# A two-layer decoder step: three program blocks become one, output weight tiles and own tokens load early, and the first attention scores sit inside the state products

### Which function is being tuned?

```python
def layer0(x, ...):
    h = rms_norm(x, g_norm)
    fq, fk, fv, ff, fg, rq, rk, rv, rg = _split(h @ w_in, EVEN_COLS)
    fq, fk = rms_norm(fq, g_q), rms_norm(fk, g_k)
    logf = log_sigmoid(ff + b_f)
    c = cumsum(logf)                                   # over the tokens
    s = fq @ fk.T * HEAD_DIM ** -0.5 + c[q] - c[k]     # causal
    o_fox = softmax(s) @ fv                            # 8 heads of 64
    S = sum over tokens of decay * rope(rk) x rv       # retention state, 8 heads of 64 x 128
    o_ret = intra-chunk part + rope(rq) @ S * decay
    m = concat(o_fox * silu(fg), layer_norm(o_ret) * silu(rg))
    return x + m @ w_out                               # 1536 -> 1024

def layer1(x, ...):
    u, v, gate = split(rms_norm(x, g_norm) @ w_in)     # 3 x 2048
    v = layer_norm(gelu(v))
    sv = tril(w_spatial[g]) @ v + b_spatial            # inside chunks of 128
    return x + (gelu(u) * sv * silu(gate)) @ w_out     # 2048 -> 1024
```

### What does the change do?

The three blocks become one: each part returns its functions per engine, and these run one after another. What the ends of blocks ordered is now written out as waits on banks, stores and counters. Of the eight output weight tiles of layer 0 (768 KB each), tiles 4 to 6 get places of their own, over buffers that only the end of layer 1 uses, and are loaded in `attend`, with tiles 2 and 3 of the ring. The own tokens for the residual are loaded in `attend` too. The scores of the first two heads stand before the last of eight groups of state products. In all scores the bias product takes 64 rows in place of 128, so that two heads' products use two halves of the rows. In `project` ScalarE squares the queries and keys ahead of the log forget values, and a scan replaces ten steps of a running sum. In layer 1 the squares are added on VectorE, and one matmul in place of eight sums them over the rows. The diff leaves out that the bodies are moved one level to the left.

```diff
+APART = (G_EO + 4, G_EO + 5, G_EO + 6)
-SLOTS_OF = [... else ((g - G_EO + 2) % SLOTS,) for g in range(len(GROUPS))]
+SLOTS_OF = [... else (SLOTS + APART.index(g),) if g in APART
+            else ((g - G_EO + 2 - sum(f < g for f in APART)) % SLOTS,) for g in range(len(GROUPS))]
...
+        def scores(pe, c):
+            heads = (2 * c, 2 * c + 1)
+            for odd, h in enumerate(heads):
+                banks.open(pe, ("s", h), 4 + 2 * odd)
+            for h in heads:
+                pe.matmul(banks.one(("s", h), 2 * BANK)[:, SEQ - P:SEQ], ident[:], causal[:], start=True,
+                          stop=False, skip_group_check=True)
+            for half in (1, 0):
+                cols = slice(BANK * half, BANK * half + BANK)
+                for odd, h in enumerate(heads):
+                    rows = slice(HD * odd, HD * odd + HD)
+                    pe.matmul(banks.one(("s", h), 2 * BANK)[:, cols], fq_own[rows, c, :], k_t[rows, c, cols],
+                              start=(half == 0), stop=False, skip_group_check=True)
+            for half in (1, 0):
+                cols = slice(BANK * half, BANK * half + BANK)
+                for odd, h in enumerate(heads):
+                    rows = slice(HD * odd, HD * odd + HD)
+                    mm = pe.matmul(banks.one(("s", h), 2 * BANK)[:, cols], sel[rows, h, :], bias[rows, cols],
+                                   start=False, stop=True, skip_group_check=True)
+                    if half == 0:
+                        mm.then_inc(banks.full(("s", h)), 1)
...
-        project(nc, a, S, tensors, e)
+        first = project(nc, a, S, tensors, e)
         e.m_t = sb("m_t", [P, KM, NO])
-        attend(nc, a, S, tensors, e)
-        finish(nc, a, S, tensors, e)
+        second = attend(nc, a, S, tensors, e)
+        third = finish(nc, a, S, tensors, e)
+        with nc.Block() as block:
+            @block.tensor
+            def _(pe):
+                first[0](pe)
+                second[0](pe)
+                third[0](pe)
...
# project, tensor: in the loop over the groups of state products
+                if k == KD - 2:
+                    pe.wait_ge(bias_ready, 6)
+                    pe.wait_ge(fq_ready, 4)
+                    pe.wait_ge(fk_ready, 3)
+                    banks.wait_read(pe, ("k_turned", NP - 1))
+                    e.scores(pe, 0)
# project, scalar
-                act.wait_ge(ab_ready, 1)
-                act_steps.did(act.activation(ab, ab, ACT.Exp))
-                act_steps.wait(act)
-                act.activation(ab, ab, ACT.Ln, bias=e.one[0:H, :]).then_inc(ln_ready, 1)
...
                 act.activation(qk_sq[:, 0], fq_t[:], ACT.Square).then_inc(qk_squared, 1)
                 act.activation(qk_sq[:, 1], fk_t[:], ACT.Square).then_inc(qk_squared, 1)
+            act.wait_ge(ab_ready, 1)
+            act_steps.did(act.activation(ab, ab, ACT.Exp))
+            act_steps.wait(act)
+            act.activation(ab, ab, ACT.Ln, bias=e.one[0:H, :]).then_inc(ln_ready, 1)
# project, vector
-                dve_steps.did(dve.tensor_copy(later_f[:, 0:SEQ - 1], log_f[:, 1:SEQ]))
                 dve_steps.did(dve.memset(later_f[:, SEQ - 1:SEQ], 0.0))
-                far = 1
-                while far < SEQ:
-                    dve_steps.wait(dve)
-                    dve_steps.did(dve.tensor_tensor(later_f[:, 0:SEQ - far], later_f[:, 0:SEQ - far],
-                                                    later_f[:, far:SEQ], ALU.add))
-                    far *= 2
+            later = log_f[:, SEQ - 1:0:-1]
+            dve_steps.did(dve.tensor_tensor_scan(later_f[:, SEQ - 2::-1], later, later, 0.0, ALU.add, ALU.min))
# attend, tensor
-                def scores(c):
...
-                    for h in heads:
-                        out = banks.one(("s", h), 2 * BANK)
-                        for half in range(2):
-                            cols = slice(BANK * half, BANK * half + BANK)
-                            pe.matmul(out[:, cols], e.sel[:, h, :], e.bias[:, cols], start=False, stop=(half == 0))
-                        pe.matmul(out[:, SEQ - P:SEQ], e.ident[:], e.causal[:], start=False, stop=True).then_inc(
-                            banks.full(("s", h)), 1)
...
-                scores(0)
                 own(G_RV, "rv", 0)
                 own(G_RV, "rv", 1)
...
+                    if n == 0:
+                        banks.wait_read(pe, ("g_t", KD - 1))
# attend, sync
+            banks.wait_written(sp, ("g_t", KD - 1))
                 for dst, name in constants:
                     sp.dma_start(dst[:], a[name]).then_inc(const_landed, 16)
...
-                for g in range(G_EO, G_EO + SLOTS):
+            for g in (G_EO, G_EO + 1):
                     e.load_weights(sp, g)
+            banks.wait_written(sp, ("v_nat_new", 1))
+            sp.wait_ge(q_ready, 2)
+            e.load_own(sp)
                 sp.wait_ge(e.stored, 16 * e.n_stored[0])
+            sp.wait_ge(o_normed, 3)
+            for g in APART[:2]:
+                e.load_weights(sp, g)
+            for g in (G_EO + 2, G_EO + 3, APART[2]):
+                e.load_weights(sp, g)
# attend, scalar
+            act.activation(e.warm[:], e.one[:], ACT.Exp)
+            banks.wait_written(act, ("g_t", KD - 1))
...
+                if c == 0:
+                    e.take_state_rows(KD - 1)
# finish
+        apart0, m2 = e.overlaid(ctx, [("weights_apart0", [P, KM * P])], [("m2", [P, KG, NO])])
+        apart1, v_nat = e.overlaid(ctx, [("weights_apart1", [P, KM * P])], [("mixed_v", [P, GW])])
+        apart2, y = e.overlaid(ctx, [("weights_apart2", [P, KM * P])], [("y", [P, KD, NO])])
...
+                pe.wait_ge(e.m_ready, H + 1)
...
-                    if i >= 2:
-                        sum_squares(i - 2)
-                sum_squares(KD - 2)
                 e.own_tile(pe, G_V, "v1", 0, h1, 4, h1_ready)
-                sum_squares(KD - 1)
+            banks.open(pe, "x1_ss", 4)
+            pe.wait_ge(x1_summed, 1)
+            pe.matmul(banks.one("x1_ss", NO), e.ones[:], x1_sum[:], start=True, stop=True).then_inc(banks.full("x1_ss"), 1)
...
-                sp.dma_start(x_own[:], a["x_own_t"]).then_inc(own_landed, 16)
-                sp.dma_start(g_odd[:], a["norm_odd_t"]).then_inc(own_landed, 16)
...
-                for g in range(G_EO + SLOTS, len(GROUPS)):
+            for g in range(APART[2] + 1, len(GROUPS)):
                     e.load_weights(sp, g)
```

More of the change, by code:

```diff
@@ new lines, in vector @@
+            dve.wait_ge(fox_landed, 32)
+            dve.wait_ge(cleared, 1)
+            dve.tensor_copy(e.sel[:], e.sel_in[:]).then_inc(bias_ready, 1)
+            dve_steps.wait(dve)
+            dve_steps.did(dve.scalar_tensor_tensor(later_f, later_f, 1.0 / SCALE, key_mask, ALU.mult, ALU.add))
+            dve_steps.wait(dve)
+            dve.tensor_copy(e.bias[0:H, :], later_f).then_inc(bias_ready, 1)
+            dve.tensor_copy(e.bias[HD:HD + H, :], later_f).then_inc(bias_ready, 1)
+            dve.wait_ge(bias_ready, 3)
@@ new lines, in vector @@
+            dve.tensor_tensor(e.bias[32:32 + H, :], later_f, e.bias[0:H, :].bitcast(F32), ALU.subtract).then_inc(
+                bias_ready, 1)
+            dve.wait_ge(bias_ready, 5)
+            dve.tensor_copy(e.bias[HD + 32:HD + 32 + H, :], e.bias[32:32 + H, :].bitcast(F32)).then_inc(bias_ready, 1)
+            for n in range(2):
+                banks.wait_read(dve, ("qk_ss", n))
+            dve_steps.did(dve.reciprocal(qk_rs, qk_rs))
+            dve_steps.wait(dve)
+            for odd in range(2):
+                rows = slice(HD * odd, HD * odd + HD)
+                dve.scalar_tensor_tensor(e.fq_own[rows, :, :], fq_t[rows, :, 0:P], g_q[rows], qk_rs[rows, 0, :, 0:P],
+                                         ALU.mult, ALU.mult).then_inc(fq_ready, 1)
+                dve.scalar_tensor_tensor(e.q_new[rows, :, DL * odd:DL * odd + DL], fq_t[rows, :, P:NO], g_q[rows],
+                                         qk_rs[rows, 0, :, P:NO], ALU.mult, ALU.mult).then_inc(fq_ready, 1)
@@ L903, in attend @@
         p_t = probs_t[1]
[L904 removed]
+        top, neg, total, inv = e.top, e.neg, e.total, e.inv
         index = e.index
@@ L1120, in _ @@
-                for c in range(HP):
-                    mm = pe.matmul(out[0:DL, SROWS * c:SROWS * c + SROWS], k_rot[:, c, P:NO], q_pad[:, c, :, P:NO],
-                                   start=(c == 0), stop=True, skip_group_check=True)
-                mm.then_inc(banks.full("scores_new"), 1)
-                own(G_RG + 1, "rg", 0)
-                for use in ("k_nat", "k_nat_new", ("v_nat", 0), ("v_nat", 1), ("v_nat_new", 0), ("v_nat_new", 1)):
-                    banks.wait_read(pe, use)
@@ L1196, in _ @@
-                own(G_RG + 1, "rg", 3)
-                out = e.single(pe, "neg_col")
-                pe.wait_ge(row_ready, 1)
-                pe.matmul(out[:, 0:1], row_neg[:], e.one[0:1, :], start=True, stop=True).then_inc(banks.full("neg_col"), 1)
```

(194 more changed lines are left out.)

2286 lines of the change are left out of this document (1075 added, 1211 removed).

### Where does the old version spend its time?

How to read it: one execution, slowest core, us unless ns; L and a number is a source line. 1 busy time by engine, 2 the same in 40 slices (tenths; PEclk the granted TensorE clock), 3 DMA queues, 4 the chain that set the end, 5 groups by cost and what they waited for, 6 DMA issues and landing times. The chain is left out here.

```text
span 532.0 us, 8944 instructions; the slowest of 8 cores (524.5 to 532.0 us)
## 1 busy us (share of the span) xinstructions
PE 498.2 (94%) x3809; PEld 437.7 (82%) x3809; DVE 254.5 (48%) x454; ACT 151.8 (29%) x257; POOL 21.1 (4%) x28
## 2 busy tenths in 40 slices
PE   2999999999999979989999799998789999999998
PEld 1788988888886958868889689784689999999997
DVE  3878654446236779515454452393113117635300
ACT  4742230051122881124234222433003112431100
POOL 0000000000000000020000410210000000000000
PEclk9999999999999979999999999899989999999999
DMA  7940080004003622048425999763488999865981
GB/s 209 334 128 0 15 299 24 1 1 159 0 1 114 206 86 73 22 145 257 170 78 158 299 323 285 244 239 120 100 269 310 289 290 304 277 248 195 307 301 57
DMA packets 19454, 92.28 MB, mean 173 GB/s; under 512 B 4008, under 2 KB 5680, under 8 KB 10968
## 3 DMA queue, kind: packets, MB, share of 16 engines
q1 hardware_dynamic: 17064, 74.81, 42.8%
q0 software_dynamic: 2352, 16.91, 10.1%
HBM read 90.07 MB, written 1.64 MB: 172 GB/s over the span
## 5 line engine op out<-in xcount | busy, mean ns | idle before, releaser
L211 PE MATMUL psum<-h,weights 128*128 128x132 f32 x768 | 87.7, 276 | 0.7 <-DVE normed L1787 0.7
L211 PEld LDWEIGHTS psum<-h,weights 128*128 128x128 f32 x768 | 86.9, 190 | 0.8 <-DVE normed L1787 0.8
L362 PE MATMUL psum<-w_high,h_high 128*128 128x512 f32 x168 | 68.3, 406 | 11.5 <-DVE w_low_v L711 11.5
L211 PE MATMUL psum<-h_own,weights 128*128 128x132 f32 x640 | 76.5, 278 | 1.9 <-ACT fv_t L550 0.6
L211 PEld LDWEIGHTS psum<-h_own,weights 128*128 128x128 f32 x640 | 73.5, 190 | 3.9 <-issue 0.9
L364 PE MATMUL psum<-w_high,h_low 128*128 128x512 f32 x168 | 67.1, 400 | 0.0
L362 PEld LDWEIGHTS psum<-w_high,h_high 128*128 128x128 f32 x168 | 32.1, 191 | 19.1 <-issue 10.4
L363 PE MATMUL psum<-w_low,h_high 128*128 128x512 f32 x112 | 43.9, 392 | 0.0
L364 PEld LDWEIGHTS psum<-w_high,h_low 128*128 128x128 f32 x168 | 31.9, 190 | 7.7
L1787 DVE TENSOR_TENSOR normed<-psum,rs 128x132 f32<-128x132 f32 x48 | 14.2, 296 | 44.3 <-PE psum L211 42.5
L211 PE MATMUL psum<-m,weights 128*128 128x132 f32 x256 | 29.0, 276 | 0.0
(11 more groups left out here) (331 smaller groups left out, 693.6 us busy)
## 6 DMA issues: line engine op xcount, KB each, us to landing
weights<-group SPq DMA_DIRECT2D x50, 1024.0 KB, 5.5
weights<-group SPq DMA_DIRECT2D x8, 768.0 KB, 11.3
x_again<-x_before SPq DMA_DIRECT2D x7, 512.0 KB, 7.7
scratch<-x_before_t SPq DMA_DIRECT2D x6, 512.0 KB, 9.9
weights<-group SPq DMA_DIRECT2D x4, 512.0 KB, 9.4
k_dec<-x_own_t SPq DMA_DIRECT2D x1, 528.0 KB, 11.8
x_own<-x_own_t SPq DMA_DIRECT2D x1, 528.0 KB, 4.0
scratch<-x_before_t SPq DMA_DIRECT2D x2, 256.0 KB, 5.5
```

The costliest lines, as they stand in the source:

```text
L211: mm = pe.matmul(out[:, 0:NO], w[:, k, P * i:P * i + P], rhs[:, k, :], start=(k == 0), stop=(k == rows - 1))
L362: pe.matmul(banks.one(use), h_high[:, k, tokens], w_high[:, k, :], start=(k == 0), stop=False)
```

### What were the times without the change?

| what | before |
|---|---|
| time, median of 3 runs | 534.31 us |
| time of the profiled execution | 534.47 us |
| its span, slowest core | 532.0 us |
| spans of the 8 cores | 524.5 to 532.0 us |
| PE busy | 498.2 us (94%) |
| PEld busy | 437.7 us (82%) |
| DVE busy | 254.5 us (48%) |
| ACT busy | 151.8 us (29%) |
| POOL busy | 21.1 us (4%) |
| mean granted clock, slowest core | 0.981 |
| DMA | 92.28 MB, 173 GB/s mean |

### What was predicted before the run?

TensorE, busy for 94% of the span, was taken as the bound. Waits 10.8, clock 3.4 and 1.5, sums 1.7 and scores 2.0 made 19.4 us, against 2 us for new waits: 517 us expected, between 509 and 525.

### Faster or slower?

The kernel now needs 3.8% less time.

The kernel after the change takes 514.37 us against 533.87 us for the one before: a ratio of 0.9618, 95% interval 0.9577 to 0.966. It is 3.8% faster.

The account below looks back on a forecast made before the run.

Parts of the forecast that it names:

- allowance for new waits: Set against the gains: 2 us, as tiles 2 to 6 queue behind normalised retention output and layer 1's weight stream starts earlier.
- ScalarE squares queries and keys first: At the products summing squared queries and keys: TensorE's 3.6 us wait for ScalarE ends, and 1.5 us of clock returns.
- The end of the first block: At the first seam between blocks: 1.4 us of TensorE's waiting goes.
- The output projection: At the second seam: waits of 3.7 us for own tokens and 2.1 us for weights go, both loaded in attention.
- The size of that step: Besides those waits, the clock falls after each: a tile takes 4.61 us, not 2.86; twice 1.7 gives 3.4 us.
- Seven sums fewer: Seven of eight summing products leave TensorE, about 0.24 us each once pipelined: 1.7 us.
- Scores with 64 rows: In the scores, bias products of two heads share rows, saving two passes a pair, some 0.5 us: 2 us over four pairs.
- Layer 1's stream of weights: Strongest way to the other side: this stream or late output tiles return the gain as waits; about 538 us, no separate chance.

### Why was the prediction right, and where it was not?

The kernel went from 533.87 to 514.37 us, 19.5 us less; forecast were 517 us and a range of 509 to 525. The main cause is that TensorE, which is busy all the time otherwise, lost waits and the stretches of low clock behind them in two places. In the output projection of layer 0, putting back the old order of loads (own tokens late, and the weight tiles that had got places of their own back in the ring) cost 5.1 us of 8.4 gained there. Around the state products, putting back ScalarE's old order alone cost 5.9 us of 8.5 gained; putting back the three blocks alone cost 2.6 us.

That the gains forecast, 19.4 us before an allowance for new waits, came so near to the 19.5 us is partly luck: the parts missed in opposite directions. As a mean of the cores, from the state products to the first transposed softmax 7.0 us were forecast and 8.5 came; for the later scores 1.5 and 1.5; in the output projection and the sums behind it 10.9 and 8.4. The mean core gained 18.8 us in all, the slowest 19.5.

Point by point:

- **ScalarE squares queries and keys first.** Forecast 3.6 us of waiting plus 1.5 us of clock; with the old order put back alone it was 3.8 plus 2.1, a mean over the cores. The mechanism was as told. The Trainium skill, "TensorE: Matmul & The Clock Gate", in "Part 1: The HAM clock gate", has two levels, full clock when busy and half when idle; the trace agrees, with 3.86 us for eight records at a granted clock of 0.50 and 1.94 us for the same eight after the change.
- **The end of the first block.** Forecast 1.4 us, the idle time at it. With the blocks put back in the changed kernel, two undisturbed cores lost 2.55 us from the state products on. That is not the same barrier as in the kernel before: with the scores of the first heads in front of it, it also holds back their maxima on VectorE and ScalarE's table. Before, these scores came behind the barrier, nothing was ready to be held back, and TensorE did not wait for their softmax. For that kernel the forecast fits: 43.6 us after, plus 2.1 of clock, 1.4 of idle time, 0.6 for a pair's scores and 0.7 for slower state products, makes 48.4 of the 48.5 us measured from the squares' sums to the first transposed softmax. This is a sum and not a run.
- **The output projection.** This is the step that failed in its reason, and partly in its size: "with both loaded in attention these should go", each load for its own wait. The waits went (the long one stood in front of the third tile, the first that needs a bank back from VectorE), but the separate places of the three tiles had no part in it. With these tiles back in the ring, and the own tokens early, the kernel took 513.44 us and this stretch 77.90 us, against 77.85. With the own tokens late as well it took 82.93, and with the own tokens late alone 79.44. The own tokens alone cost more where the clock fell behind their wait: 81.8 and 82.1 us on two further cores. On the three undisturbed cores that waited for a tile when both were late it took 83.0 us, against 79.0 on the two cores with the own tokens late alone that waited as briefly for these: a late tile costs 4.0 us when own tokens and constants are ahead of it, and nothing when they are not. The wait for weights was a wait for what the sync engine issued first. The tile was issued 3.6 us into the stretch before, 2.4 us with both late and 1.1 us with the own tokens early, and issue to arrival was 9.5 us behind these loads. The Trainium skill, "DMA: Bandwidth & Descriptors", section "Queues, rings and completion order", says that each DMA engine takes the descriptors of one ring in order; the medians of 9.6 us behind these loads and 7.0 us without them agree with that, and no run here separates it from a plain shortage of bandwidth.
- **The size of that step.** Waits and clock there were put at 3.7 + 2.1 + 3.4 = 9.2 us. Without the sums, the mean core gained 8.42 - 1.58 = 6.8 us. The rows were those of the slowest core; its stretch took 88.4 us against a mean of 86.3. A fall of the clock was counted behind each wait. On all 8 cores of the kernel before it came behind the first wait (4.5 to 5.8 us from one tile's start to the next, against 2.92 at full clock), but behind the second only on the three cores that waited 2.1 us or more.
- **Fewer products.** Seven sums fewer: forecast 1.7 us, 1.58 with all eight put back alone. Scores with 64 rows: forecast 2.0 us over four pairs, as two passes saved a pair; the stretch with the three later pairs is 1.48 us shorter, 0.49 a pair. No run took this part alone, but nothing else of the change alters TensorE's products in that stretch. The size was right, the reason only in part. The Trainium skill, in "Part 3: Packing small matmuls — row/col tiling" of "TensorE: Matmul & The Clock Gate", says that products in different row groups run concurrently; the trace agrees: four bias records of a pair now take 1.04 us where two of one head took 0.73. But from their start to the next work these four fell only from 1.11 to 0.97 us. Most came ahead of them: they now start 1.42 us behind the first score record, and did so 1.92 us behind it before.
- **The allowance of 2 us for new waits** was not needed. Layer 1's stream of weights kept up: the stretch from the output projection to layer 1's transposes is 77.85 us on every core, and the stretch behind it did not change (65.63 and 65.65). That is why the time ended 2.6 us under the forecast, although the output projection gave less than was put down for it.

What the two late loads leave of the output projection is 8.42 - 5.08 - 1.58 = 1.76 us. The kernel before waited longer there, 4.5 us a core in both waits together against 3.8 in the run with both late, which fits the load of the own tokens: the end of the second block held it back by another 1.2 us. The 1.0 us left then goes by subtraction to the clock, which fell behind the first wait on 8 of 8 cores before and on 3 of 6 in that run. Three things stay open: the second block's end was not tried together with the late loads; no run moved the first scores back behind the state products, so what they give by themselves is not known; and every run that starts from the changed kernel has the faster step between state products (0.227 against 0.232 us), also with three blocks or with ScalarE's old order, so its cause is neither of these and stays open.

### What carries over to other kernels?

A wait for a transfer names the transfer that came last, not what delayed it: look at what was issued ahead of it in the same queue before giving it memory of its own. When the busiest engine hardly waits, its short waits are still worth more than their length, by the lower clock behind them and by what a barrier keeps other engines from doing meanwhile. Read gains by stretches between landmarks on every core: the slowest core's rows overstate what a change gives to all.

### What did the runs show of the hardware that was not expected?

The length of a wait alone does not tell whether the clock falls behind it. In the output projection, over the kernel before and the two runs with late own tokens, TensorE waited 20 times for 2.1 us or more at full clock; behind 18 of these waits the clock fell to half. It held behind 2.77 us on one core (own tokens late) and behind 3.02 us on another (tiles in the ring as well), and fell behind 2.69 us on a core of the first of these runs. Behind the 15 waits there of up to 2.05 us it never fell, but in retention it did behind one of 2.04 us, on a core of the run with the tiles alone in the ring. A barrier shortly before the wait is not what decides: in the two runs with late own tokens there was none, and the clock fell behind 7 of their 9 long waits. So a forecast can count the fall as likely behind such a wait, and not as certain.
